# A two-layer diffusion trunk on eight cores: in the third pass one normalisation moves ahead of two additions, and the last block's product is split by chunks

### What is the reference?

```python
def mixer_c(h, p):
    w_in, ln_g, ln_b, w_s, b_s, w_out = p
    ...
    u, v, gate = jnp.split(h @ w_in, 3, axis=-1)
    u = jax.nn.gelu(u)
    v = layernorm(jax.nn.gelu(v), ln_g, ln_b)
    ...
    sv = jnp.einsum('gpq,bnqgc->bnpgc', w_s, vb) + b_s.T[:, :, None]
    return (u * sv * jax.nn.silu(gate)) @ w_out

def trunk(x, cond, layer_p, even_p, odd_p, cache_ckv, cache_kpe):
    for l in range(DEPTH):
        shift, scale, gate = jnp.split(jax.nn.silu(cond) @ w_ada[l] + b_ada[l], 3, axis=-1)
        h = rmsnorm(x, norm_pre[l]) * (1 + scale) + shift
        ...                       # even l: attention and pooling; odd l: mixer_c
        x = x + gate * rmsnorm(out, norm_post[l])
```

### Which lines change?

In the blocks with a successor, the addition of tile 1 is taken out of `d2` into a stage of its own, `d3`, and stands behind the norm of tile 2, so that norm 1, the scaling of the transposes, norm 2, addition 1 and addition 2 follow each other on VectorE. Two norms are then held at once: the second buffer is `m2`, which `sv` uses in other stretches, and `z` picks one of the two in turn. In the last block tiles 0 and 1 of the last product do chunks 0 to 5 when six chunks are ready, and chunks 6 and 7 when all are. Waits on `g_ok`, `x1_ok` and `y_ok` follow from the shared buffer.

```diff
-    def fin2(s):
-        stage("d2", {"d2": 1}, psl=s["sl"], psn=s["sn"], prs=s["rs"], t=s["t"], **block(s["b"]))
+    def fin2(s, add=True):
+        stage("d2", {"d2": 1, "z": 1}, psl=s["sl"], psn=s["sn"], prs=s["rs"], t=s["t"], **block(s["b"]))
+        s["z2"] = plan[-1]["z"]
+        if add:
+            fin3(s)
+
+    def fin3(s):
+        stage("d3", {"d3": 1}, z2=s["z2"], t=s["t"], **block(s["b"]))
...
             d2 = fin1(b, 2)
-            fin2(d1)
+            fin2(d1, add=False)
             trans3(nb)
-            fin2(d2)
+            fin2(d2, add=False)
+            fin3(d1)
+            fin3(d2)
             back = fin1(b, 3)
         else:
             d = [fin1(b, t) for t in range(2)]
+            d[0]["split"], d[1]["split"] = tuple(d), ()
...
+        z = [z3[:], m2[:].rearrange("p i c -> p (i c)")]
...
+            def last_product(a, k0, k1):
+
+                for i in range(2):
+                    for kk in range(k0, k1):
+                        ins = e.matmul(SL[a["sl"]][:, i * 512:(i + 1) * 512], gT[:, kk, a["t"] * 128:(a["t"] + 1) * 128],
+                                       W_outc[:, kk, i * 512:(i + 1) * 512], start=kk == 0, stop=kk == 7)
+                return ins
...
-                    if a["t"] == 0:
+                    if a["t"] == 0 and "split" not in a:
                         e.wait_ge(g_ok, 8 * (a["b"] + 1))
+                    if "split" in a:
+                        for s_ in a["split"]:
+                            if s_["t"]:
+                                e.wait_ge(free[s_["sl"]], s_["sn"])
+                            else:
+                                e.wait_ge(g_ok, 8 * a["b"] + 6)
+                            last_product(s_, 0, 6)
+                        e.wait_ge(g_ok, 8 * (a["b"] + 1))
+                        last_product(a, 6, 8).then_inc(done)
+                        continue
...
                 elif k == "sv":
                     e.wait_ge(full[sl], sn + 1)
+                    e.wait_ge(x1_ok, a["a2"])
+                    if a["d3"]:
+                        e.wait_ge(y_ok, a["d3"])
...
-                    e.scalar_tensor_tensor(out=z3[:], in0=SL[a["psl"]][:], scalar=rstd[:, a["prs"] % 8, 0:1], in1=gateP1[:], op0=ALU.mult,
+                    e.scalar_tensor_tensor(out=z[a["z"] % 2 if a["sv"] else 0], in0=SL[a["psl"]][:], scalar=rstd[:, a["prs"] % 8, 0:1], in1=gateP1[:], op0=ALU.mult,
                                            op1=ALU.mult).then_inc(free[a["psl"]])
                     e.wait_ge(free[a["psl"]], a["psn"] + 1)
-                    e.tensor_tensor(out=x3[b % 2][:, t, :], in0=z3[:], in1=x3[b % 2][:, t, :], op=ALU.add).then_inc(y_ok)
+                elif k == "d3":
+                    b, t = a["b"], a["t"]
+                    e.tensor_tensor(out=x3[b % 2][:, t, :], in0=z[a["z2"] % 2], in1=x3[b % 2][:, t, :], op=ALU.add).then_inc(y_ok)
```

More of the change, by code:

```diff
@@ L41, in make_plan @@
     n = dict(s0=0, s1=0, s2=0, s3=0, o=0, m=0, rs=0, sq=0, xn=0, kd=0, t=0, u=0, g=0, q=0, p=0, qt=0, st=0, ada=0, adad=0,
-             unit=0, tail=0, a=0, a2=0, a3=0, v=0, vn=0, ug=0, sv=0, d=0, d2=0, h=0)
+             unit=0, tail=0, a=0, a2=0, a3=0, v=0, vn=0, ug=0, sv=0, d=0, d2=0, d3=0, z=0, h=0)
     plan = []
@@ L212, in out2 @@
     def out2(s):
-        stage("a2", {"rs": 1, "sq": 1, "a2": 1}, psl=s["sl"], psn=s["sn"], prs=s["rs"], t=s["t"], **block(s["b"]))
+        stage("a2", {"rs": 1, "sq": 1, "a2": 1, "z": 1}, psl=s["sl"], psn=s["sn"], prs=s["rs"], t=s["t"], **block(s["b"]))
         return plan[-1]
@@ L767, in sync_program @@
                         e.dma_start(out=gateP0[:], in_=gp_d[0, 1:2].partition_broadcast(128)).then_inc(gp_in[0], 16)
-                elif k == "d2":
+                elif k == "d3":
                     b, t = a["b"], a["t"]
-                    e.wait_ge(y_ok, a["d2"] + 1)
+                    e.wait_ge(y_ok, a["d3"] + 1)
                     e.dma_start(out=rows(b, t, 1, "y")[:, 0, :], in_=x3[b % 2][:, t, :]).then_inc(y_out[b % 2], 16)
@@ L1413, in vector_program @@
                         e.wait_ge(gp_in[0], 16 if b < N_SB else 32)
-                    if a["d2"]:
-                        e.wait_ge(y_ok, a["d2"])
+                    if a["d3"]:
+                        e.wait_ge(y_ok, a["d3"])
                     if a["a2"]:
                         e.wait_ge(x1_ok, a["a2"])
+                    if a["sv"]:
+                        e.wait_ge(g_ok, 2 * a["sv"])
                     e.wait_ge(rstd_ok, a["prs"] + 1)
-                    e.scalar_tensor_tensor(out=z3[:], in0=SL[a["psl"]][:], scalar=rstd[:, a["prs"] % 8, 0:1], in1=gateP0[:], op0=ALU.mult,
+                    e.scalar_tensor_tensor(out=z[a["z"] % 2 if a["sv"] else 0], in0=SL[a["psl"]][:], scalar=rstd[:, a["prs"] % 8, 0:1], in1=gateP0[:], op0=ALU.mult,
                                            op1=ALU.mult).then_inc(free[a["psl"]])
                     e.wait_ge(free[a["psl"]], a["psn"] + 1)
-                    e.tensor_tensor(out=x3[b % 2][:, t, :], in0=z3[:], in1=x3[b % 2][:, t, :], op=ALU.add).then_inc(x1_ok)
+                    e.tensor_tensor(out=x3[b % 2][:, t, :], in0=z[a["z"] % 2 if a["sv"] else 0], in1=x3[b % 2][:, t, :], op=ALU.add).then_inc(x1_ok)
                 elif k == "a3":
```

### Where does the old version spend its time?

The page is one execution under the profiler, slowest core; times in us unless marked ns, Lnnn a source line. Parts: engine busy times, 40 slices in busy tenths (PEclk is TensorE's granted clock), DMA queues, the critical chain, the costliest instruction groups (busy, mean ns, idle before and its releaser), DMA issues.

```text
span 1866.9 us, 34594 instructions; the slowest of 8 cores (1861.8 to 1866.9 us)
## 1 busy us (share of the span) xinstructions
PE 1783.7 (96%) x12645; PEld 922.9 (49%) x12645; DVE 923.0 (49%) x1490; ACT 1008.3 (54%) x1415; POOL 272.3 (15%) x460
## 2 busy tenths in 40 slices
PE   5789999999999999999999999999999999999997
PEld 1344545445555555555555554444444444444443
DVE  3355656522334333311111135777777767777775
ACT  1354555447777777777777765433424434334342
POOL 2211111100000200000000001312313213223130
PEclk9899999999999999999999999999999999999998
DMA  9969897441312983121010003113113022030111
GB/s 249 210 168 248 253 268 215 130 136 47 96 58 78 192 186 102 62 81 52 2 52 1 13 12 102 68 46 113 57 57 113 18 97 81 34 125 35 68 46 45
DMA packets 62841, 187.41 MB, mean 100 GB/s; under 512 B 9427, under 2 KB 20819, under 8 KB 58197
## 3 DMA queue, kind: packets, MB, share of 16 engines
q1 hardware_dynamic: 51462, 167.05, 27.8%
q0 software_dynamic: 9776, 18.04, 6.3%
q10 hardware_dynamic: 1440, 0.12, 0.1%
HBM read 153.62 MB, written 47.49 MB: 108 GB/s over the span
## 4 chain that ended last, share of the span: by engine, by line
PE 82%; DVE 6%; DMA 4%; issue 3%; POOL 3%; ACT 2%; SPq 1%; DVEq 0%; ACTq 0%; POOLq 0%
PE ps L789 40%; PE ps L957 14%; PE ps L971 13%; PE ps L954 8%; PE ps L861 3%; DMA sb_ada_f<-w_ada0s 1%; DVE sb_z L1486 1%; POOL sb_epsd L1496 1%; POOL sb_rstd L1498 1%; DMA sb_W_piT<-w_piT 1%; ACT sb_junk L1061 1%; PE ps L934 1%; DMA sb_x1b<-xs 1%; PE ps L1041 1%; DVE sb_h1T L1432 1%
## 5 line engine op out<-in xcount | busy, mean ns | idle before, releaser
L1136 ACT ACTIVATE sb_PT<-ps 128x1024 bf16<-128x1024 f32 x552 | 535.4, 1021 | 163.5 <-PE ps L954 163.4
L957 PE MATMUL ps<-sb_q,sb_ckvT 128*128 128x512 bf16 x1088 | 327.8, 383 | 3.2 <-DVE sb_qb L1344 2.0
L971 PEld LDWEIGHTS ps<-sb_ckv_aug,sb_PT 128*128 128x128 bf16 x4416 | 275.9, 98 | 76.6 <-issue 13.8
L971 PE MATMUL ps<-sb_ckv_aug,sb_PT 128*128 128x129 bf16 x4416 | 304.2, 220 | 4.4 <-DVE sb_Oc L1350 2.8
L789 PE MATMUL ps<-sb_h1T,sb_W_inc 128*128 128x512 bf16 x1280 | 282.8, 379 | 0.0
L1496 POOL TENSOR_SCALAR sb_epsd<-sb_ms 128x1 f32<-128x1 f32 (+1 forms) x150 | 66.4, 442 | 1091.7 <-ACT sb_junk L1061 1089.3
L1350 DVE COPY sb_Oc<-ps 128x387 f32<-128x387 f32 (+1 forms) x60 | 27.2, 510 | 368.6 <-PE ps L971 368.6
L789 PEld LDWEIGHTS ps<-sb_h1T,sb_W_inc 128*128 128x128 bf16 x1280 | 124.1, 98 | 143.9
L1061 ACT ACTIVATE sb_junk<-ps 128x1024 bf16<-128x1024 f32 (+2 forms) x160 | 106.9, 675 | 151.6 <-PE ps L789 111.5
L954 PE MATMUL ps<-sb_q,sb_kpeT 64*128 64x512 bf16 x1088 | 167.0, 383 | 0.0
L789 PE MATMUL ps<-sb_W_inc,sb_h1T 128*128 128x512 bf16 x640 | 141.9, 382 | 11.8 <-DVE sb_z L1486 8.6
(11 more groups left out here) (165 smaller groups left out, 1966.1 us busy)
## 6 DMA issues: line engine op xcount, KB each, us to landing
sb_ada_s<-w_ada SPq DMA_DIRECT2D x32, 512.0 KB, 5.1
sb_x<-xs SPq DMA_DIRECT2D x6, 2048.0 KB, 21.7
sb_xT<-xsT SPq DMA_DIRECT2D x6, 2048.0 KB, 14.4
sa_d<-sb_sa SPq DMA_DIRECT2D x8, 1024.0 KB, 23.0
sb_sa<-sa_d SPq DMA_DIRECT2D x8, 1024.0 KB, 8.8
sb_x3a<-xs SPq DMA_DIRECT2D x16, 512.0 KB, 5.9
sb_x3b<-xs SPq DMA_DIRECT2D x16, 512.0 KB, 6.1
ys<-sb_x3a SPq DMA_DIRECT2D x16, 512.0 KB, 3.4
```

What stands on the lines that cost most here:

```text
L957: ins = e.matmul(out, ckvT[:, j * 128:(j + 1) * 128], q_[:, h0 + h, p0:p0 + w], start=not rope_first, stop=rope_first)
L971: ins = e.matmul(O_acc(n0 + n_), P_[:, c:c + 128], ckv_aug[:, j, 0:129], start=new and (n0 + n_) % 3 == 0, stop=(a["end"] or not a["sample ...
L1136: e.activation(out=PT[:, a["f"] % 4], in_=SL[a["sl"]][:], func=AF.Exp, scale=SM_SCALE).then_inc(free[a["sl"]])
```

### How long did it take before?

| | before |
|---|---|
| time, median of 3 runs | 1944.32 us |
| lowest and highest | 1866.19 and 2038.14 us |
| the profiled execution's own time | 1868.02 us |
| its span (slowest core) | 1866.9 us |
| spans of all cores | 1861.8 to 1866.9 us |
| mean granted TensorE clock | 0.988 to 0.992 |
| TensorE busy | 1783.7 us, 96% |
| VectorE busy | 923.0 us, 49% |
| ScalarE busy | 1008.3 us, 54% |
| share of TensorE in the chain that ended last | 82% |

### Did it help?

Change in run time: -0.71%.

The changed kernel is a little faster: the ratio of the times is 0.9929, with a 95% interval of 0.9914 to 0.9943, about 13 us of 1866. The profiled execution took 1853.37 us against 1868.02 us, with a span of 1852.3 us against 1866.9 us. Some executions of both kernels had one die at a lower granted clock (up to 2096.86 us with the change, 2038.14 us without), which puts the median over all executions at 1888.59 us; the ratio leaves them out.

A forecast was written before the change was run, and what follows sets the result against it. TensorE was taken to hold the third pass. Closing the nine short waits gives 8 us, the last product's earlier start and clock together 6 us: 1868.0 less 14 is 1854; 1853 was taken, range 1845 to 1866.

The forecast's parts named there:

- The short waits: At block ends TensorE waits nine times for VectorE's norm, 8.6 us; norm ends 0.95 us sooner, saving 8 us.
- The long wait: Before the last block's product TensorE idles 5.61 us; starting on six chunks moves the start by about 4.3 us.
- The clock: In the last product, the first ten of 64 matmuls, at granted 0.50, should run at 1.00: some 2 us.
- The tail: Behind the last matmul, the remaining work was to stay the same.
- The way to slower: Additions moved back delay next block's first statistics or tile 3's norm; nine hand-overs lose 2.45 us each: 1884 us.

### Why was the prediction right?

The forecast was 14 us less, 1853 us, and no change beyond 2%. Measured was a ratio of 0.9929 (0.9914 to 0.9943), about 13 us, and 1853.37 us in the profiled execution. The main cause is that two kinds of waits of TensorE, on the path that ends last, became shorter: nine short ones at the ends of blocks, 8.6 us before and none listed after, and a long one ahead of the last block's product, 5.61 us before and 1.42 us after, together with the half clock that followed it. Either part alone was timed. The new order of norms and additions alone gave a ratio of 0.9966 (0.9955 to 0.9977) and a third pass 6.2 us shorter, the split of the last product alone 0.9978 (0.9966 to 0.9989) and 5.4 us. Together that is 11.6 us, against 11.8 us for the whole change; the product of the two ratios, 0.9944, lies just above the whole change's interval, which the width of their own intervals allows.

Over the third pass, from the start of block 2's first product to the last addition, the profiled cores of the two kernels lost 11.81 us (619.82 to 608.01). By start times it splits as follows.

| step | before | after | difference |
|---|---|---|---|
| eight blocks, up to the start of the last matmuls ahead of the last product | 592.27 | 585.90 | -6.37 |
| from there to the last product's start | 6.21 | 2.03 | -4.18 |
| the last product | 16.04 | 13.97 | -2.07 |
| from its end to the end of the last addition | 5.30 | 6.11 | +0.81 |

The hand-over from one block to the next that lies ahead of this stretch gained 0.85 us too (4.72 to 3.87 us), so the change is worth 12.7 us on these cores. The rest of the 14.6 us between the two spans, 1.9 us, was there before block 2 began and outside that hand-over; the median core's span fell by about 13 us. The two parts were forecast 1.3 us too large together, so that the profiled time lies within 0.4 us of 1853 is in part luck.

**The short waits: mechanism right, size a little too large.** The step was that tile 2's norm ends 0.95 us sooner once tile 1's addition stands behind it, and that nine waits close almost wholly, 8 us. What was measured is 0.85 us at a hand-over (4.55 to 3.70 us from the start of tile 3's product to the next block's first product), and 0.80 us on average over eight. The norm could not gain the full 0.95 us, since the scaling of the transposed rows starts 0.10 us after the transposes' end (1781.09 to 1781.19), not at it. The average is lower than 0.85 because at the last hand-over but one the transposes waited 0.53 us for the rows that they read, where before it was 0.17; with the split alone the longest of these waits is 0.5 us too, so it does not come with the new order. Its cause is open. The norm's end still sets the start: in the kernel before, after, and in the three variants with another order or split, the next product began 0.37 us after that norm ended. About 0.25 us a hand-over is left, which no list of waits shows, since the profile models the ends of matmuls. The second buffer alone removed almost nothing: with the old order and both buffers the nine waits were 8.2 us, against 8.6 us before. Nor was the earlier scaling of the transposed rows enough: with tile 1's addition between scaling and norm the scaling was just as early, yet the waits grew to 14.8 us and the third pass was 5.9 us longer than with the old order and the same split.

**The long wait: right.** The idle fell from 5.61 to 1.42 us, the start moved by 4.18 us where 4.3 was forecast; the first six of the eight chunks were there when the forecast said, 1.88 us after the start of the matmuls ahead (1.87 us before).

**The clock: right.** TensorE's granted clock was 0.50, 1.2 GHz, for the first ten matmuls after 5.6 us of idle, and 1.00, 2.4 GHz, for all 64 after 1.4 us. The gain is 2.07 us; forecast were 2. That the idle is the cause was tried on the kernel before: with 22 added matmuls in the idle, and the product itself no earlier released, the product ran at 1.00 from its first matmul, took 13.97 us, and the third pass was 2.1 us shorter. The Trainium skill, in "TensorE: Matmul & The Clock Gate", section "HAM oscillation — how this bites in real kernels", says that a long enough gap between bursts of matmuls throttles TensorE back to half rate, and the trace agrees: 0.50 behind 5.6 us, 1.00 behind 1.4 us.

**The tail: wrong by 0.8 us.** The step was that the work behind the last matmul stays the same. It went from 5.30 to 6.11 us, because the end of the chain passed to VectorE: two tiles now finish about 1 us apart, so norms and additions queue there, 2.93 us a tile, of which 0.31 us is the pause between an addition and the next norm, and tile 3's norm begins 1.12 us after its factor is ready. With the split alone the tail was 6.10 us, so it comes with the split; the account of the queue is read from the trace, and no run tried to shorten it.

**The way to slower: did not happen.** The two additions moved behind the norm were feared to hold up the next block's first statistics or the norm of tile 3, which follows them. The additions end at 1786.75 in the last hand-over, and those statistics begin at 1789.54, after 2.79 us in which VectorE was idle waiting for ScalarE. Tile 3's norm starts 6.58 us after the next block's first product does; before it was 6.52 us.

### What carries over to other kernels?

When a matmul waits for a PSUM tile, only the instruction that reads the tile has to be early; the additions behind it can go after the matmul is released, if a second buffer holds their operand. Before an idle of TensorE is counted, look at the granted clock of the matmuls behind it: here 5.6 us of idle cost another 2.1 us. After a wait has been removed, compare start to start, since a wait of a quarter of a microsecond can vanish from the list of waits and still be there, and look again at which engine ends the tail.

### What did the runs show of the hardware?

An instruction of VectorE that waits on the semaphore of the one directly ahead started later here than one without such a wait. Behind an addition of 1.23 us the next addition, without a wait on it, started 1.14 us after it (1784.39 to 1785.53 in the changed kernel), 0.09 us before its end; a norm with such a wait started 1.52 us after an addition of 1.22 us, 0.31 us of that idle (1799.67 to 1801.19, with the addition put ahead of the norm). That the second instruction is a norm is not the reason: behind the scaling, on which it does not wait, the norm started 0.08 us before the scaling's end (1783.01, in the changed kernel). The Trainium skill, in "VectorE: DVE Perf Modes", section "The DRAIN you can't avoid", reports for eight copies in a row that a semaphore after each cost nothing extra. Here the difference was 0.38 us, and the measurement decides for this kernel.

The 0.38 us is not the price of that one wait alone, for the norm has three more waits behind it in the program. An addition whose only wait is the one on the norm directly ahead starts 0.11 us after that norm's end (1784.28 to 1784.39, in the changed kernel), which is 0.20 us later than without a wait. That the rest goes to the three further waits fits these numbers, but no run took them away.
